# RMS norms behind the products in a two-layer hybrid trunk: raw x transposed in halves, evictions scaled by rstd

## Chip, cores and metric

One Trainium2 chip, one core. The metric is the device time of one launch in microseconds. Before the change the median of three runs is 1464.9 us (1464.04 to 1466.41).

## The reference

x is 256 tokens by 1024 channels, float32. Two layers; each is a mixer (mLSTM heads beside spatial gating), then a channel mixer: a dense SwiGLU in layer 0, eight experts with top-2 routing in layer 1. Each of the four parts starts with an RMS norm.

```python
def rmsnorm(x, g):
    y = x * lax.rsqrt(jnp.mean(x * x, axis=-1, keepdims=True) + EPS)
    return y * g
...
for l in range(DEPTH):
    h = rmsnorm(x, mix_norm_g[l])
    x = x + hybrid_mixer(h, w_in[l], ...)      # proj = h @ w_in; silu(conv(x_m)), gelu(u), gelu(v), sigmoid(o)
    h = rmsnorm(x, ffn_norm_g[l])
    x = x + (swiglu(h, w1, w3, w2) if l == 0 else moe_ffn(h, w_router, w1, w3, w2))
return rmsnorm(x, final_norm_g)
```

All four products with the normed h are linear in it, so a token's factor 1/rms may be applied to h or to the product's result.

## The kernel before

The queues of all engines are written out by hand, with counting semaphores. Tokens are two tiles of 128 (`t`), channels eight blocks of 128 (`k`).

**Products.** Every float32 operand is split into a high part (fp32r, ScalarE: `high13`, `high2`, the copies into `hT_h`) and the remainder (VectorE: `low13`, `low2`, `hT_l`), and each product is three TensorE matmuls (`mm3`, L1187 to L1192). Weights come in items of 1 MB: four k blocks by 512 columns, two items for one set of columns. They land in a ring of seven slots; split parts live in two slots (`s13h`, `s13l`), so `high13(n)` on ScalarE (L562, split at L567) waits until TensorE is done with item n-2, and `low13(n)` (L795) and then `parts13(n)` on TensorE wait behind it. Down-projection weights go the same way in pieces of 128 rows (`high2`, `low2`, two slots).

**A norm** (n = 0: mixer 0, 1: dense, 2: mixer 1, 3: experts). ScalarE squares token tile 0 (L583), VectorE tile 1 (L786) and makes the variance (L790), GpSimd raises it to -0.5 (L475), VectorE multiplies the identity by rstd, `diag` (L811), and TensorE multiplies each block of x with `diag` (L1198), which transposes and scales it at once, eight blocks by two tiles into four PSUM banks. ScalarE evicts each block with the gain as scale (`hT_h`, L592), VectorE takes the remainder (`hT_l`, L823). The engines' `norm` calls stand ahead of all use of h. On TensorE nothing but the norm stands between the last product of one part and the first of the next.

**A mixer** starts with b = its first item. Items b and b+1 (passes a = 0 and 1 over k) give x_m by heads (four heads, banks 4 and 5), b+2 and b+3 v, b+4, b+5 u, b+6, b+7 o, b+8 to b+11 the output product. ScalarE evicts x_m (L610), VectorE runs the convolution on it (L840, L843) for heads 0 and 1, then `low13(b + 3)`, then heads 2 and 3. The output product ends with four calls of `output_product(1, half, t)`, one for each PSUM bank; VectorE adds the banks to x (`add_to_x`, L1005).

**The dense layer** is 11 steps u. In each, items n and n+1 give up and gate columns (bank pair u % 2), then the down product of step u-1 runs block by block (b = 0, 1), each block into all four output banks. ScalarE makes the silu (L692) from PSUM, VectorE multiplies it with the other half in PSUM (L1017), and both split the product (L699, L1022) and the down weights (L574, L800).

**The first loads.** SyncE issues x (L371), eight small parameter loads (L376 to L380; TensorE transposes them at L1373 and the gains come from that), items 0 and 1, the mixer's other parameters (L389 to L396), then all further items.

The router product with its logits (copied by VectorE at L1041 and L1043), the gather (L1452) and the expert steps (L1466 to L1507) follow.

## Time and profile before

| | |
|---|---|
| median of the runs | 1464.9 us |
| span of the profiled execution | 1463.3 us |
| TensorE busy | 1406.3 us |
| VectorE, ScalarE busy | 1150.3, 932.9 us |
| GpSimd busy | 165.6 us |
| DMA, mean | 286 GB/s |

The page is one profiled execution. PE is TensorE's matmuls, PEld its weight loads, DVE VectorE, ACT ScalarE, POOL GpSimd, SP SyncE. The chain of waits follows back from the last instruction what released each step. float32 matmuls appear as two instructions each, transposes and fp32r products as one. Times in the rows count from the span's start.

### The profile page before, as it was taken

The page shows a single profiled execution, that of the slowest core. Times are in us where ns is not written, and L with a number is a line of the kernel's source. Part 1 is how long each engine was busy: PE and PEld are TensorE (multiplying, and loading weights), DVE is VectorE, ACT ScalarE, POOL GpSimd, SP SyncE. Part 2 cuts the span into 40 slices and gives each one's busy share as a digit, 9 for nine tenths or more (in the row PEclk, how much of TensorE's full clock was granted, in tenths as well). Part 3 has the DMA queues.
Part 4 walks back from the last instruction along what each step waited for, and adds up shares of the span by engine and source line. Part 5 has one row for each costly group of instructions (what it writes and reads, how often), then busy time and mean ns, then how long its engine had stood idle before and what let it go on. Part 6 is the DMA issues. An engine that isn't in the chain of part 4 may idle for free.

```text
span 1463.3 us, 21226 instructions
## 1 busy us (share of the span) xinstructions
PE 1406.3 (96%) x7117; PEld 1186.6 (81%) x7117; DVE 1150.3 (79%) x1190; ACT 932.9 (64%) x966; POOL 165.6 (11%) x288
## 2 busy tenths in 40 slices
PE   7998999989979999999999999999999999999995
PEld 6888999988867887888788788878878887887884
DVE  5775554456778898888989889799888989898895
ACT  5545443334547777777777677777777777776773
POOL 0201000002110110111111111111101101111110
PEclk9999999999989999999999999999999999999998
DMA  9446557523328999999899999999999999999981
GB/s 319 152 133 226 188 181 224 186 87 116 125 92 295 360 366 322 358 366 369 304 366 368 320 356 367 332 341 366 365 319 365 365 321 357 365 368 300 366 290 58
DMA packets 317573, 417.94 MB, mean 286 GB/s; under 512 B 16684, under 2 KB 272788, under 8 KB 317524
## 3 DMA queue, kind: packets, MB, share of 16 engines
q1 hardware_dynamic: 282020, 288.05, 60.9%
q0 software_dynamic: 35504, 129.25, 23.1%
q8 instruction: 29, 0.48, 0.1%
q14 instruction: 20, 0.16, 0.0%
HBM read 416.21 MB, written 1.05 MB: 285 GB/s over the span
## 4 chain that ended last, share of the span: by engine, by line
PE 87%; issue 5%; DVE 4%; ACT 2%; SPq 1%; DMA 1%; POOL 0%; DVEq 0%; POOLq 0%; ACTq 0%
PE pb L1490 38%; PE pb L1507 20%; PE pb L1191 20%; PE pb L1452 2%; ACT s13h L567 2%; PE pb L1497 2%; PE pb L1198 1%; DVE s2l L800 1%; PE pb L1273 1%; PE pb L1255 1%; PE pb L1466 1%; DVE s13l L795 1%; DMA w<-in_w_in 1%; DVE x_sb L1115 0%; DVE x_sb L1005 0%
## 5 line engine op out<-in xcount | busy, mean ns | idle before, releaser
L795 DVE TENSOR_TENSOR s13l<-w,s13h 128x2048 fp32r<-128x2048 f32 x270 | 618.8, 2292 | 191.9 <-ACT s13h L567 191.5
L567 ACT ACTIVATE s13h<-w 128x2048 fp32r<-128x2048 f32 x270 | 517.0, 1915 | 216.4 <-PE pb L1490 139.2
L1490 PE MATMUL pb<-s13h,hT_h 128*128 128x512 f32 x896 | 359.5, 401 | 0.0
L1490 PE MATMUL pb<-s13h,hT_l 128*128 128x512 f32 x896 | 350.3, 391 | 0.0
L1490 PE MATMUL pb<-s13l,hT_h 128*128 128x512 f32 x896 | 349.1, 390 | 0.0
L800 DVE TENSOR_TENSOR s2l<-w,s2h 128x1024 fp32r<-128x1024 f32 x246 | 291.3, 1220 | 5.9 <-ACT s2h L574 5.9
L574 ACT ACTIVATE s2h<-w 128x1024 fp32r<-128x1024 f32 x246 | 248.3, 1048 | 11.5 <-PE pb L1507 11.5
L522 POOL DMA_DIRECT2D w<-in_moe_w x224 | 118.9, 531 | 913.1 <-DVE s2l L800 905.1
L1490 PEld LDWEIGHTS pb<-s13h,hT_l 128*128 128x128 f32 x896 | 168.1, 188 | 37.1
L1490 PEld LDWEIGHTS pb<-s13l,hT_h 128*128 128x128 f32 x896 | 168.7, 188 | 32.5
L1490 PEld LDWEIGHTS pb<-s13h,hT_h 128*128 128x128 f32 x896 | 168.2, 188 | 31.9 <-DVE hT_l L1106 0.2
L1507 PE MATMUL pb<-s2h,gT_h 128*128 128x512 f32 x448 | 139.6, 393 | 1.2 <-DVE gT_l L1140 1.2
L1507 PE MATMUL pb<-s2h,gT_l 128*128 128x512 f32 x448 | 138.4, 390 | 0.0
L1507 PE MATMUL pb<-s2l,gT_h 128*128 128x512 f32 x448 | 138.3, 390 | 0.0
L1191 PE MATMUL pb<-hT_h,s13h 128*128 128x256 f32 (+1 forms) x416 | 117.8, 283 | 0.0
L1191 PE MATMUL pb<-hT_h,s13l 128*128 128x256 f32 (+1 forms) x416 | 117.6, 283 | 0.0
L1191 PE MATMUL pb<-hT_l,s13h 128*128 128x256 f32 (+1 forms) x416 | 117.6, 283 | 0.0
L739 ACT ACTIVATE arena<-pb 128x256 f32<-128x256 f32 x112 | 43.2, 385 | 92.3 <-PE pb L1490 92.3
L1507 PEld LDWEIGHTS pb<-s2h,gT_l 128*128 128x128 f32 x448 | 84.1, 188 | 17.9
L1507 PEld LDWEIGHTS pb<-s2l,gT_h 128*128 128x128 f32 x448 | 84.1, 188 | 17.8
L1507 PEld LDWEIGHTS pb<-s2h,gT_h 128*128 128x128 f32 x448 | 82.8, 188 | 18.0 <-DVE gT_l L1140 1.5
L1191 PEld LDWEIGHTS pb<-hT_h,s13h 128*128 128x128 f32 (+1 forms) x416 | 78.9, 190 | 0.3
(224 smaller groups left out, 1453.6 us busy)
## 6 DMA issues: line engine op xcount, KB each, us to landing
w<-in_moe_w SPq DMA_DIRECT2D x448, 512.0 KB
w<-in_moe_w POOLq DMA_DIRECT2D x224, 512.0 KB, 6.6
w<-in_dense_w SPq DMA_DIRECT2D x40, 512.0 KB
w<-in_w_in SPq DMA_DIRECT2D x16, 1024.0 KB
w<-in_dense_w POOLq DMA_DIRECT2D x21, 512.0 KB, 4.9
w<-in_w_out SPq DMA_DIRECT2D x8, 1024.0 KB
w<-in_dense_w SPq DMA_DIRECT2D x4, 384.0 KB
x_sb<-in_x SPq DMA_DIRECT2D x1, 1024.0 KB, 5.1
```

The lines of the kernel that those rows point to most:

```text
L522: pool.dma_start(w2[n][:], moe_w2[0, bass.ds(e, 1), i * P:(i + 1) * P, :] .rearrange("a p d -> p (a d)")).then_inc(w2_rdy[n], 16)
L567: nc.scalar.activation(s13h[:, n % 2], w13_wide[n % R13], ACT.Copy).then_inc(w13_hi, 1)
L574: nc.scalar.activation(s2h[:, m % 2], w2[m % R2][:], ACT.Copy).then_inc(w2_hi, 1)
L739: nc.scalar.activation(m_sil[:, u % 2, :], pb[:, u % 2, 0:UF], ACT.Silu).then_inc(esil_r, 1)
L795: V.tensor_tensor(s13l[:, n % 2], w13_wide[n % R13], s13h[:, n % 2].bitcast(fp32), ALU.subtract).then_inc(w13_lo, 1)
L800: V.tensor_tensor(s2l[:, m % 2], w2[m % R2][:], s2h[:, m % 2].bitcast(fp32), ALU.subtract).then_inc(w2_lo, 1)
L1191: ins = mm(out, x[a], w[b], start=start and i == 0, stop=stop and i == 2)
L1198: ins = mm(pb[:, norm_bank(n) + k // 2, 256 * (k % 2) + P * t:256 * (k % 2) + P * t + P], x_sb[:, t, k * P:(k + 1) * P], diag[:, t, :], st ...
L1452: ins = mm(pb[:, 2 + i, (k % 4) * PASS:(k % 4 + 1) * PASS], xs[:, t, k * P:(k + 1) * P], onehot[:, t, :], start=t == 0, stop=t == NT - 1)
L1490: ins = mm(pb[:, u % 2, :], a[:, x, :], w[:, c % 2, k, :], start=x == 0 and i == 0, stop=x == KD - 1 and i == 2)
L1497: ins = nc.tensor.transpose(pb[:, 6, b * P:(b + 1) * P], m_g[:, u % 2, b * P:(b + 1) * P], ident[:])
L1507: ins = mm(pb[:, 4 + half, :], a[:, b, 0:PASS], w[:, b, half * 512:(half + 1) * 512], start=u == 0 and b == 0 and i == 0, stop=u == NE - 1 ...
```

## The change

- TensorE transposes raw x with the identity (`transpose_x`), half 0 (k 0 to 3) and half 1 (k 4 to 7) apart. Half 0 waits only for the additions into x's first 512 columns. For norms 1 and 3 it stands ahead of the last of the four output products, for norm 2 ahead of the last bank of the last down product; half 1 stands behind the first part of the products of half 0. For norms 1 and 3 the parts of h lie shifted by four blocks (`place`), as the output products still read the other four.
- rstd goes to the results. Where tokens are rows, ScalarE's gelu and sigmoid take it as scale. Where tokens are columns, TensorE spreads it over all partitions (ones x `diag`, `spread_rstd`), ScalarE copies it (`rstd_b`, `copy_rstd`), and VectorE multiplies: x_m is evicted by VectorE now, and in the dense loop VectorE scales the gate half before the silu and the up half, and then multiplies. The logits are scaled by token.
- The last down product goes bank by bank instead of block by block (`last_dense_down`), and waits for both blocks first. VectorE splits the remainders of mixer 1's first two items ahead of the last additions to x. The router's weights are split earlier, in mixer 1.
- SyncE loads x's first half, item 0, x's second half, items 1, 2 and 3, and then the mixer's parameters. The eight small loads go to ScalarE's queue.

The diff, cut (semaphores, buffers and the scales of gelu and sigmoid are left out; its order is that of the file: bank and place, SyncE, ScalarE, VectorE, TensorE):

```diff
+            return 4 * (n % 2)
+
+        def place(n, k):
+
+            return (k + 4) % KD if n % 2 else k
 
...
-            sp.dma_start(x_sb[:], x[0].rearrange("(t p) d -> p t d", p=P)).then_inc(s_x, 16)
-            for name, ap in (("mix_norm_g", mix_norm_g), ("ffn_norm_g", ffn_norm_g),
...
-                sp.dma_start(prm[r:r + n, :], ap.rearrange("l (k p) -> (l k) p", p=P)).then_inc(s_prm, 16)
...
-            load_w_in(0, 0)
+            xt = x[0].rearrange("(t p) d -> p t d", p=P)
+            for a in range(2):
+                sp.dma_start(x_sb[:, :, a * 512:(a + 1) * 512], xt[:, :, a * 512:(a + 1) * 512]).then_inc(s_x[a], 16)
+                load_w_in(0, 0, a)
+            for a in range(2):
+                load_w_in(0, 1, a)
 
...
+            for name, ap in (("mix_norm_g", mix_norm_g), ("ffn_norm_g", ffn_norm_g),
...
+                act.dma_start(prm[r:r + n, :], ap.rearrange("l (k p) -> (l k) p", p=P)).then_inc(s_prm, 16)
...
+            def copy_rstd(n, bank):
+
+                act.wait_ge(rb_ps, n + 1)
+                nc.scalar.activation(rstd_b, pb[:, bank, 0:SEQ], ACT.Copy).then_inc(rb_r, 1)
...
             def mixer(l):
                 b = 2 * w13_item(l, 0)
-                norm(2 * l, b + 1)
+                if l == 0:
+                    squares(0)
+                    high13(0, b)
+                    act.wait_ge(s_prmT, 1)
+                    hT_high(0, 0)
+                    hT_high(0, 1)
+                    high13(0, b + 1)
+                else:
+                    high13(0, b)
+                    high13(0, b + 1)
+                    hT_high(2, 0)
+                    squares(2)
+                    hT_high(2, 1)
+                copy_rstd(2 * l, 7)
                 high13(0, b + 2)
-
-                for i in range(2):
-                    if i == 0:
-                        act.wait_ge(xm_ps, l + 1)
-                    else:
-                        act.wait_ge(s13_used, done13(b + 1))
-                    nc.scalar.activation(xmT[:, 2 * i:2 * i + 2, CW - 1:], pb[:, 4 + i, :]
-                                         .rearrange("p (h s) -> p h s", h=2), ACT.Copy).then_inc(xm_sb, 1)
                 high13(0, b + 3)
...
             mixer(0)
-            norm(1, 2 * w13_item(0, MIX) + 1)
+            hT_high(1, 0)
+            high13(0, 2 * w13_item(0, MIX) + 1)
+            squares(1)
+            hT_high(1, 1)
             for u in range(ND):
 
                 n = 2 * w13_item(0, MIX + u)
+                if u == 0:
+                    copy_rstd(1, 2)
                 if u < ND - 1:
                     high13(0, n + 2)
-                act.wait_ge(s13_used, done13(n + 1))
-                if u >= 1:
-                    act.wait_ge(g_r, u)
-                p = 2 * (u % 2)
-                nc.scalar.activation(d_sil, pb[:, p:p + 2, 0:SEQ], ACT.Silu).then_inc(sil_r, 1)
+                act.wait_ge(da_r, u + 1)
+                nc.scalar.activation(d_sil, d_sil, ACT.Silu).then_inc(sil_r, 1)
                 if u < ND - 1:
                     high13(0, n + 3)
...
-            high13(0, 2 * w13_item(1, 0))
             mixer(1)
-            act.wait_ge(s_small, 64)
-            nc.scalar.activation(wr_h, wr[:], ACT.Copy).then_inc(wrh_r, 1)
-            norm(3, W13_MOE + 1)
+            hT_high(3, 0)
+            hT_high(3, 1)
+            squares(3)
+            act.wait_ge(rstd_r, 4)
+            nc.scalar.activation(xs[:, 0, :], x_sb[:, 0, :], ACT.Copy, scale=rstd[:, 0:1]).then_inc(xs_a, 1)
+            high13(0, W13_MOE + 1)
...
+                    spread_rstd(0)
+                    low13(0, b)
+                    hT_low(0, 0)
+                    hT_low(0, 1)
+                    low13(0, b + 1)
                 V.memset(xmT[:, :, 0:CW - 1], 0.0).then_inc(s_pad, 1)
                 V.memset(v_tok[:, :, :, DH:DH + 1], 1.0).then_inc(s_vone, 1)
                 low13(0, b + 2)
 
+                dve.wait_ge(rb_r, 2 * l + 1)
+                for i in range(2):
+                    if i == 0:
+                        dve.wait_ge(xm_ps, l + 1)
+                    else:
+                        dve.wait_ge(s13_used, done13(b + 1))
+                    V.tensor_tensor(xmT[:, 2 * i:2 * i + 2, CW - 1:], pb[:, 4 + i, :].rearrange("p (h s) -> p h s", h=2),
+                                    rstd_b.unsqueeze(1).to_broadcast((P, 2, SEQ)), ALU.mult).then_inc(xm_sb, 1)
...
                 low13(0, b + 11)
-                for half in range(2):
-                    for t in range(NT):
-                        if t == 0:
-                            dve.wait_ge(wo_ps, 2 * l + half + 1)
-                        else:
-                            dve.wait_ge(s13_used, done13(b + 10 + half))
-                        add_to_x(half, t, half * 2 + t)
-                    if half == 0:
-                        low13(0, b + 12)
-                dve.wait_ge(x_upd, 4 * (2 * l + 1))
+                n = 2 * l + 1
+                dve.wait_ge(wo_ps, 2 * l + 1)
+                add_to_x(0, 0, 0)
+                dve.wait_ge(s13_used, done13(b + 10))
+                add_to_x(0, 1, 1)
+                low13(0, b + 12)
+                hT_low(n, 0)
+                dve.wait_ge(wo_ps, 2 * l + 2)
+                add_to_x(1, 0, 2)
+                dve.wait_ge(s13_used, done13(b + 11))
+                add_to_x(1, 1, 3)
+                if l:
+                    hT_low(n, 1)
+                dve.wait_ge(x_upd, 4 * n)
+                squares(n)
+                if l == 0:
+                    low13(0, b + 13)
+                variance(n)
+                if l == 0:
+                    hT_low(n, 1)
+                    spread_rstd(n)
...
             for u in range(ND):
                 n = 2 * w13_item(0, MIX + u)
                 if u < ND - 1:
                     low13(0, n + 2)
-                dve.wait_ge(sil_r, u + 1)
+                dve.wait_ge(s13_used, done13(n + 1))
                 if u >= 1:
                     dve.wait_ge(gl_r, 2 * u)
                 p = 2 * (u % 2)
-                V.tensor_tensor(d_g, d_sil, pb[:, p:p + 2, SEQ:2 * SEQ], ALU.mult).then_inc(g_r, 1)
+                scale = rstd_b.unsqueeze(1).to_broadcast((P, 2, SEQ))
+                V.tensor_tensor(d_sil, pb[:, p:p + 2, 0:SEQ], scale, ALU.mult).then_inc(da_r, 1)
+                V.tensor_tensor(d_g, pb[:, p:p + 2, SEQ:2 * SEQ], scale, ALU.mult).then_inc(up_rd, 1)
+                dve.wait_ge(up_rd, u + 1)
+                dve.wait_ge(sil_r, u + 1)
+                V.tensor_tensor(d_g, d_sil, d_g, ALU.mult).then_inc(g_r, 1)
                 if u < ND - 1:
                     low13(0, n + 3)
                 for b in range(2):
                     dve.wait_ge(gh_r, 2 * u + b + 1)
                     V.tensor_tensor(gT_l[:, b], d_g[:, b], gT_h[:, b].bitcast(fp32), ALU.subtract).then_inc(gl_r, 1)
                     low2(0, 2 * u + b)
-            for i in range(4):
-                if i < 3:
-                    dve.wait_ge(down_ps, i + 1)
-                else:
-                    dve.wait_ge(s2_used, done2(2 * ND - 1))
+            low13(0, 2 * w13_item(1, 0))
+            low13(0, 2 * w13_item(1, 0) + 1)
+            for i in range(3):
+                dve.wait_ge(down_ps, i + 1)
                 add_to_x(i // 2, i % 2, 4 + i)
+            hT_low(2, 0)
+            dve.wait_ge(s2_used, done2(2 * ND - 1))
+            add_to_x(1, 1, 7)
             dve.wait_ge(x_upd, 8)
+            squares(2)
+            variance(2)
+            hT_low(2, 1)
+            spread_rstd(2)
             mixer(1)
...
-            link(V.tensor_copy(logits, pb[:, 6, 0:NT * E].rearrange("p (t e) -> p t e", t=NT)))
+            for t in range(NT):
+                ins = V.tensor_scalar(logits[:, t, :], pb[:, 1, t * E:(t + 1) * E], rstd[:, t:t + 1], None, ALU.mult)
+            link(ins)
...
-            def norm(n):
-                pe.wait_ge(diag_r, n + 1)
-                for k in range(KD):
+            def transpose_x(n, half):
+
+                if n == 0:
+                    pe.wait_ge(s_x[half], 16)
+                else:
+                    pe.wait_ge(x_upd, 4 * (n - 1) + 2 * half + 2)
+                for k in range(KH * half, KH * half + KH):
                     for t in range(NT):
-                        ins = mm(pb[:, norm_bank(n) + k // 2, 256 * (k % 2) + P * t:256 * (k % 2) + P * t + P],
-                                 x_sb[:, t, k * P:(k + 1) * P], diag[:, t, :], start=True, stop=True)
+                        ins = nc.tensor.transpose(
+                            pb[:, norm_bank(n) + k // 2, 256 * (k % 2) + P * t:256 * (k % 2) + P * t + P],
+                            x_sb[:, t, k * P:(k + 1) * P], ident[:])
                     if k % 2:
                         ins.then_inc(hT_ps, 1)
...
+            def spread_rstd(n, bank):
+
+                pe.wait_ge(diag_r, n + 1)
+                for t in range(NT):
+                    ins = mm(pb[:, bank, t * P:(t + 1) * P], ones_pp[:], diag[:, t, :], start=True, stop=True)
+                ins.then_inc(rb_ps, 1)
...
                 b = 2 * w13_item(l, 0)
-                norm(2 * l)
-
-
+                if l == 0:
+                    transpose_x(0, 0)
                 for a in range(2):
                     w = parts13(b + a)
                     for h in range(H):
+                        if a == 0 and h == 2:
+                            transpose_x(2 * l, 1)
+                        if a == 1 and h == 1:
+                            spread_rstd(2 * l, 7)
...
-                for half in range(2):
-                    for t in range(NT):
-                        output_product(1, half, t)
+                output_product(1, 0, 0)
+                output_product(1, 0, 1)
+                output_product(1, 1, 0)
+                transpose_x(2 * l + 1, 0)
+                output_product(1, 1, 1)
...
+            def last_dense_down(u):
+
+                pe.wait_ge(w2_lo, 2 * u + 2)
+                pe.wait_ge(gl_r, 2 * u + 2)
+                for half in range(2):
+                    c = slice(half * 512, half * 512 + 512)
+                    for t in range(NT):
+                        if half and t:
+                            transpose_x(2, 0)
+                        ts = slice(t * P, (t + 1) * P)
+                        for b, r in dense_blocks(u):
+                            ins = mm3(pb[:, 4 + 2 * half + t, :], (gT_h[0:r, b, ts], gT_l[0:r, b, ts]),
+                                      (s2h[0:r, b, c], s2l[0:r, b, c]), start=False, stop=b == 1)
+                            if half and t:
+                                ins.then_inc(s2_used, 1)
+                        if not (half and t):
+                            ins.then_inc(down_ps, 1)
...
             for u in range(ND):
+                if u == 1:
+                    pe.wait_ge(rb_r, 2)
                 if u >= 2:
-                    pe.wait_ge(g_r, u - 1)
+                    pe.wait_ge(up_rd, u - 1)
...
+                        if u == 0 and b == 1:
+                            if a == 0:
+                                transpose_x(1, 1)
+                            else:
+                                spread_rstd(1, 2)
...
-            dense_down(ND - 1)
+            last_dense_down(ND - 1)
 
             mixer(1)
 
-
-            norm(3)
             pe.wait_ge(wrl_r, 1)
             for k in range(KD):
+                if k == KH:
+                    transpose_x(3, 1)
```

## Rows read from the trace of the kernel before

**Rows 1.** The page's part on engines: busy time, share, instructions.

```profile
PE 1406.3 (96%) x7117; PEld 1186.6 (81%) x7117; DVE 1150.3 (79%) x1190; ACT 932.9 (64%) x966; POOL 165.6 (11%) x288
```

**Rows 2.** Waits of TensorE, 0 to 440: total us, times, longest.

```profile
PE pb L1198 <- DVE arena L811: 12.2, 4, 3.8
PE pb L1373 <- DMA prm<-in_b_sp: 7.9, 1, 7.9
PE pb L1438 <- DVE arena L1055: 2.5, 1, 2.5
```

**Rows 3.** Windows of 1 us: busy (count) by engine, granted clock, DMA.

```profile
13.00:14.00 1.00, 1.00 (x7) 1.00 (x7) 1.00 (x2) 0.77 (x2) 0.00 (x0) 1.00 1.20 290
17.00:18.00 1.00, 1.00 (x10) 1.00 (x10) 0.29 (x2) 0.86 (x1) 0.00 (x0) 1.00 0.95 155
117.00:118.00 1.00, 1.00 (x7) 1.00 (x6) 0.00 (x0) 0.30 (x1) 0.64 (x2) 0.50 0.88 303
431.00:432.00 1.00, 0.72 (x4) 0.72 (x4) 0.26 (x3) 0.20 (x1) 0.00 (x0) 0.50 0.00 0
```

**Rows 4.** Chain of waits, 300 to 345: start, duration, what, count.

```profile
302.42 3.92 PE pb L1191 x15
...
312.19 6.41 PE pb L1198 x32
318.59 11.52 PE pb L1191 x96
330.11 0.44 PE pb L1240 x4
330.55 10.92 PE pb L1191 x48
```

**Rows 5.** Timeline, 0 to 15: start, duration, engine, line, operation, [idle before].

```profile
6.06 1.06 ACT L583 ACTIVATE xs<-x_sb 128x1024 f32<-128x1024 f32 x1 [3.86 <-DMA x_sb<-in_x]
...
7.25 0.20 ACT L584 ACTIVATE ss<-ss 128x1 f32<-128x1 f32 x1
...
7.85 0.40 PE L1373 MATMUL pb<-ident,prm 104*128 104x104 f32 x1 [7.85 <-DMA prm<-in_b_sp]
...
9.74 1.91 ACT L567 ACTIVATE s13h<-w 128x2048 fp32r<-128x2048 f32 x1 [2.29 <-DMA w<-in_w_in]
...
11.56 0.82 ACT L592 ACTIVATE hT_h<-pb,prmT 128x256 fp32r<-128x256 f32 x2
11.76 2.29 DVE L795 TENSOR_TENSOR s13l<-w,s13h 128x2048 fp32r<-128x2048 f32 x1 [2.53 <-ACT s13h L567]
...
13.96 1.26 DVE L823 SCALAR_TENSOR_TENSOR hT_l<-pb,prmT,hT_h 128x256 fp32r<-128x256 f32 x3
...
14.94 0.36 PE L1191 MATMUL pb<-hT_h,s13h 128*128 128x256 f32 x1
```

**Rows 6.** Timeline, 96 to 146, VectorE and ScalarE.

```profile
106.19 1.28 DVE L1005 TENSOR_TENSOR x_sb<-x_sb,pb 128x512 f32<-128x512 f32 x2
...
132.89 0.60 ACT L692 ACTIVATE arena<-pb 128x512 f32<-128x512 f32 x1 [2.48 <-PE pb L1191]
```

**Rows 7.** Chain of waits, 0 to 125.

```profile
27.20 0.42 DVE arena L840
...
31.05 2.21 DVE s13l L795
...
100.71 11.41 PE pb L1191 x48
...
115.87 5.46 PE pb L1198 x32
```

**Rows 8.** Timeline, 285 to 352, VectorE.

```profile
303.79 1.23 DVE L800 TENSOR_TENSOR s2l<-w,s2h 128x1024 fp32r<-128x1024 f32 x1 [0.52 <-ACT s2h L574]
```

**Rows 9.** Chain of waits, 285 to 440.

```profile
404.51 11.36 PE pb L1191 x48
```

**Rows 10.** Timeline, 400 to 450, VectorE.

```profile
428.03 0.40 DVE L1041 COPY arena<-pb 8x256 f32<-8x256 f32 x1
```

More of the change, by code:

```diff
@@ L198, in trunk @@
         pb = ctx.enter_context(nc.psum_tensor("pb", [P, 8, 512], fp32))
-        s_x = sem("x_loaded")
+        s_x = [sem(f"x_half_loaded_{i}") for i in range(2)]
         s_prm = sem("params_loaded")
@@ L398, in _ @@
             load_mixer_params(0)
-            for i in range(1, 4):
-                load_w_in(0, i)
+            for i in range(2, 4):
+                for a in range(2):
+                    load_w_in(0, i, a)
             load_w_out(0)
@@ L411, in _ @@
             for i in range(4):
-                load_w_in(1, i)
+                for a in range(2):
+                    load_w_in(1, i, a)
             load_w_out(1)
@@ L782, in _, with squares @@
             V = nc.vector
-            def variance(n):
+            def squares(n):
                 link(V.tensor_tensor_reduce(out=xs[:, 1, :], in0=x_sb[:, 1, :], in1=x_sb[:, 1, :],
@@ L801, in low2, with spread_rstd @@
                                 ALU.subtract).then_inc(w2_lo, 1)
-            def norm(n, item):
-                if n == 0:
-                    dve.wait_ge(s_x, 16)
-                variance(n)
+            def spread_rstd(n):
                 dve.wait_ge(rstd_r, n + 1)
@@ L812, in norm, with hT_low, mixer @@
                 ins.then_inc(diag_r, 1)
-                if n == 0:
+            def hT_low(n, half):
+                g, l = ("ffn_norm_g", "mix_norm_g")[n % 2 == 0], n // 2
+                for i in (2 * half, 2 * half + 1):
+                    dve.wait_ge(hTh_r, 4 * n + i + 1)
+                    for k in (2 * i, 2 * i + 1):
+                        V.scalar_tensor_tensor(out=hT_l[:, place(n, k), :],
+                                               in0=pb[:, norm_bank(n) + i, 256 * (k % 2):256 * (k % 2) + 256],
+                                               scalar=col(g, l * KD + k), in1=hT_h[:, place(n, k), :].bitcast(fp32),
+                                               op0=ALU.mult, op1=ALU.subtract).then_inc(hTl_r, 1)
+            def mixer(l):
+                b = 2 * w13_item(l, 0)
+                if l == 0:
+                    dve.wait_ge(s_x[0], 16)
+                    dve.wait_ge(s_x[1], 16)
+                    squares(0)
+                    variance(0)
                     dve.wait_ge(s_prm_ps, 1)
@@ L816, in norm @@
                     dve.wait_ge(s_prmT, 1)
-                g, l = ("ffn_norm_g", "mix_norm_g")[n % 2 == 0], n // 2
-                if n % 2 == 0:
-                    low13(0, item - 1)
-                for i in range(4):
-                    dve.wait_ge(hTh_r, 4 * n + i + 1)
-                    for k in (2 * i, 2 * i + 1):
-                        V.scalar_tensor_tensor(out=hT_l[:, k, :], in0=pb[:, norm_bank(n) + i, 256 * (k % 2):256 * (k % 2) + 256],
-                                               scalar=col(g, l * KD + k), in1=hT_h[:, k, :].bitcast(fp32),
-                                               op0=ALU.mult, op1=ALU.subtract).then_inc(hTl_r, 1)
-                if item is not None:
-                    low13(0, item)
-            def mixer(l):
-                b = 2 * w13_item(l, 0)
-                norm(2 * l, b + 1)
+                    spread_rstd(0)
[3 more added lines that the diff above has]
+                    low13(0, b + 1)
                 V.memset(xmT[:, :, 0:CW - 1], 0.0).then_inc(s_pad, 1)
@@ L1165, in _ @@
             dve.wait_ge(x_moe, last_step * NT + 2 * NT)
+            squares(4)
             variance(4)
@@ L1375, in _ @@
             mixer(0)
-            norm(1)
             def dense_blocks(u):
@@ L1388, in dense_down @@
                     pe.wait_ge(gl_r, 2 * u + b + 1)
-                    last = u == ND - 1 and b == 1
                     for half in range(2):
```

93 lines of the change are left out of this document (50 added, 43 removed).

## The prediction

> **What bounds the kernel now.** TensorE: 96% of the span [rows 1]. I read the first page for that, then TensorE's waits up to 440 us, then the chain of waits and the timelines around the four norms. After 440 us the change touches nothing: one expert step repeats eight times on TensorE, and what comes before moves that part without altering it. In front of it TensorE waits for four scaled diagonals, 12.2 us in all, the longest 3.8, and 7.9 us for the small parameters at the start [rows 2]. A long wait costs a second time: in the microsecond from 117, after an idle of 3.8 us, the granted clock is 0.50, and it is 0.50 at 431, behind a wait of 2.5 us [rows 2, 3]; that is 1.2 against 2.4 GHz. At the very start the records say 1.00, but the diagonal matmuls run at the slow rate (7 in a microsecond, as at 117), and only the products after them run fast (10) [rows 3].
>
> The prices, all from rows. A product with 256 columns takes 0.12 us (96 in 11.52), one with 512 columns 0.23 us (48 in 10.92), at half clock twice that; a transpose of 128x128 takes 0.11 us (four in 0.44), so that a half of x is eight, 0.88 us, where both halves took 6.41 us as diagonal matmuls [rows 4]. ScalarE's split of a weight item takes 1.91 us, VectorE's remainder 2.29, each of ScalarE's evictions of x 0.41, VectorE's low part of one 0.40 [rows 5]; an addition to x 0.64 us, the silu 0.60 [rows 6].
>
> **The start (norm 0).** x's second half now lands behind a 1 MB weight item, where all of x was there at 6.06 and that item at 9.74 [rows 5]; the same 2 MB are asked for without eight small loads between. I take 8.7 (bounds 6.1 and 9.8). ScalarE's squares and read-outs took from 6.06 to 7.45, 1.4 us: done at 10.1. The split of item 0, 12.0. VectorE's remainder 14.3, the first low part of x 14.7: TensorE begins there, against 14.94 [rows 5]. The diagonal is off the path and nothing is won, since it ran beside the split of item 0.
> Then the new order costs. The transposes of half 1 stand behind heads 0 and 1 of the first pass, 24 products: 2.9 us fast, 5.8 slow. TensorE has been idle since its first transposes, so they begin slow; I take 4.7, thus 19.4. One bank of transposes 0.44, four evictions 1.7, and only then ScalarE splits item 1 (its call stands behind `hT_high(0, 1)`): 23.4; its remainder 25.8. TensorE has finished pass 0 at 23.2 and stands still until then. Before, pass 1 began at 14.94 + 48 x 0.12 = 20.7. Cost 5.1 us (3.3 with the clock high from the start, 6.6 if it stays low through both heads).
> After that ScalarE waits for the spread rstd, which TensorE makes behind head 0 of pass 1 (1.44, and four passes of float32, 0.44 to 0.8 at the rates of [rows 4]; I take 0.44, the clock being high in full work), copies it (0.4), and splits item b+2, and VectorE takes its remainder: 1.9 + 0.4 + 1.9 + 2.3 = 6.5 us behind the start of pass 1. TensorE comes at 6.6: no stall. But VectorE now also evicts the two banks of x_m, 2 x 0.65, between that remainder and the convolution; from the first convolution instruction at 27.20 to the remainder of b+3 at 31.05 are 3.85 us, and that remainder, which lies on the chain, takes 2.2 [rows 7]. So b+3 comes 1.3 us later. A product of PSUM with a broadcast row is not in the trace: bounds 0.6 (the silu from PSUM) and 1.0, nearest the addition's 0.64 [rows 6]. **Start: +6.4 us (+4.6 to +7.9).**
>
> **Norm 1, before the dense layer.** Before: the last output products run from 100.71 for 11.41 us, the diagonal matmuls end at 115.87 + 5.46 = 121.3 [rows 7], and the first two items (96 products) at 132.9, as the silu behind them shows [rows 6]. Each quarter of output products is 2.85. Now: third quarter to 109.3, transposes of half 0 to 110.2, last quarter to 113.0. x is complete 0.7 later. ScalarE's high parts of half 0 are ready at 111.5, VectorE's low parts at 112.4, so TensorE starts the dense block at 113.0. Block 0 of pass 0 ends at 115.9, transposes 116.8, block 1 119.7. ScalarE meanwhile: split of item b+13 from 113.0 to 114.95, squares and read-outs to 116.4, high parts of half 1 to 118.1; VectorE's low parts 119.1. No stall. Pass 1 with the spread (0.44) ends at 125.9. Here a new wait: ScalarE's copy of rstd waits for the spread at 123.0, and the split of item b+14 stands behind it, though its slot was free at 119.7: 123.0 + 0.4 + 1.9 + 2.3 = 127.6. TensorE waits 1.7. The old point at 132.9 is now 127.6: **-5.3 us (-6.5 to -3.5)**. The next item is ready 0.3 us before TensorE wants it.
> In the dense loop VectorE gets two products from PSUM more in each of 11 steps, 1.3 us, and the silu waits for the first. TensorE has 5.5 us of down products (24 at 0.23) and 5.8 of the next item behind the end of a step; VectorE's remainder of the second next item is ready after 0.7 + 0.6 + 1.9 + 2.3 = 5.5: hidden. Without that cover each step would cost up to 1.3.
>
> **Norm 2, before mixer 1.** The last down products now want both blocks' weights and gates at once, because they go bank by bank. Before, block 0 of them began at 302.42 [rows 4], and the remainder of block 1 ended at 303.79 + 1.23 = 305.0 [rows 8]. TensorE waits 2.6 us, new. VectorE then has two remainders of mixer 1's items ahead of the additions: ScalarE's splits end at 305.7 and 307.6, VectorE at 307.9 and 310.1, the additions at 310.8, 311.5 and 312.1. TensorE has done three of four banks at 309.3, waits 2.2 for x's first half, transposes it (312.4), and ends the last bank at 313.75. The first low part is there at 313.2: mixer 1 starts at 313.75, against 318.59 [rows 4]. Heads 0 and 1 to 316.6, transposes to 317.5, heads 2 and 3 to 320.4 (low parts of half 1 at 319.7), pass 1 with the spread to 326.6, against 330.11 [rows 4]: 3.5 won. Then, as at the start, two evictions ahead of the convolution: 326.9 + 1.3 + 3.8 + 2.3 = 334.3, where TensorE comes for b+3 at 332.5: 1.8 given back. **Norm 2: -1.7 us (-3.5 to +1).**
>
> **Norm 3, before the router.** Output products from 404.51 [rows 9]: second quarter to 410.2, third 413.05, transposes 413.95, last 416.8, x complete 417.5. Router k 0 to 3 to 418.3, transposes 419.2, high parts of half 1 at 419.6 and 420.45, low parts to 421.3. Squares 422.6, variance 422.8, GpSimd's power 423.6, xs 424.8, and there the copy of the logit rows begins, which began at 428.03 [rows 10]. The logits are scaled in two instructions instead of copied in one, +0.1. **-3.1 us (-4 to -2).**
>
> **The sum.** +6.4 - 5.3 - 1.7 - 3.1 = -3.7 us. The profiled execution's span is 1463.3; that gives 1459.6. The median of the runs shown is 1464.9, 1.6 above the span, so 1461.2. The terms at their bounds reach from -9 to +3.
>
> The clock, row first: four transposes took 0.44 us in full work [rows 4]. The Trainium skill ("TensorE: Matmul & The Clock Gate", Part 4: PE-mode transpose) gives about 275 ns for one in a kernel's context, and says that it does not count as busy for the clock as a product does. By its price a half costs 2.2 us and not 0.88, and over six halves on the path the sum would be about 8 us worse, 1469. The row stands against the price; on the clock the slow matmuls of the start [rows 3] neither confirm nor deny it.
>
> **Rivals.**
> (1) The clock (chance 0.25). The change makes new stalls of 1.7 to 2.6 us in three places. A wait of 2.5 us had 0.50 behind it [rows 2, 3]. 32 passes at 0.11 are 3.5 us, and at a partly slow clock they took 5.46 and 6.41 [rows 4, 7]: a slow stretch costs some 2 us. Two of them: +0.3, 1465.2. Against it: each stall stands in full work.
> (2) The start is cheaper (0.15): x early and the clock high, +4.2 instead of +6.4: 1459.
> (3) Slower, by the parameters (0.07). They go to ScalarE's queue and share the 16 DMA engines with 5 MB that SyncE has asked for first. They were there at 7.85 [rows 5] and now have until 11.4, as the split of item 0 ends at 12.0; each microsecond later delays everything. At 18.2 they cost 6.8, and the kernel is 0.2% slower, 1468. The Trainium skill ("DMA: Bandwidth & Descriptors", Queues, rings and completion order) has each DMA engine go round its queues packet by packet, which speaks against so late a landing.
> (4) Slower transposes (0.06). At 0.2 us each, the rate of the 32 passes in 6.41 us [rows 4], six halves cost 4.3 more: 1465.5.
> (5) The gain does not arrive (0.05): the saved norms come back as waits for the next split weights, 1464.9.
>
> **How the numbers follow.** The forecast has 0.42, from 1458.9 to 1463.5. 0.2% is 2.9 us, about what a measurement of this kernel can tell from no change. Faster by more: 0.35 of the forecast and all of rival 2, 0.50. Slower: part of 1, 3 and 4, 0.12. Between: 0.38. The range 1456 to 1466.5 leaves out the tails of 2, 3 and 4.
>
> **What would show it.** Right: no idle over 1 us between the last output product and the dense products; a wait of TensorE for the remainder of item 1 of 2 to 4 us near 23 to 27 us; one for item b+14 of 1.7; one of 2.6 ahead of the last down products and about 2 ahead of the transposes behind them; one for b+3 of 1 to 2 in both mixers; the expert steps unchanged. Wrong: a first product after 17 us, VectorE's remainders late in the dense loop, or 0.50 in the stretches around the new stalls.

## The result and the profile after

The changed kernel takes 1475.6 us (median of four runs, 1474.1 to 1477.3), the kernel before, run beside it, 1465.7 (four runs, 1464.0 to 1467.2): a ratio of 1.0061 [1.0044, 1.0077]. It is slower by about 10 us, where 3.7 faster was forecast. The profiled executions have spans of 1475.2 and 1463.3; the 11.9 us between them are what is explained here.

The first page of the changed kernel, engines and the granted clock by slices:

```profile
PE 1409.9 (96%) x7065; PEld 1184.5 (80%) x7065; DVE 1164.1 (79%) x1215; ACT 930.9 (63%) x965; POOL 164.7 (11%) x288
...
PEclk9999999979899999999999999999999999999997
```

TensorE's busy time was 1406.3 [rows 1]. It does less work now, and is busy for 3.6 us longer: a first hint that its instructions, not only its waits, have become longer. The page hides that in its 96%; slice 9 (295 to 332 us) shows it with a 7.

TensorE's waits up to 450 us (us in total, times, longest):

```profile
PE pb L1460 <- DMA prm<-in_b_sp: 9.7, 1, 9.7
PE pb L1259 <- DVE s13l L825: 6.9, 4, 2.5
PE pb L1259 <- DVE hT_l L846: 6.6, 2, 5.6
PE pb L1538 <- DVE arena L1106: 3.3, 1, 3.3
PE pb L1259 <- DVE s2l L830: 2.7, 1, 2.7
...
PE pb L1259 <- DVE hT_l L1024: 1.9, 2, 1.0
```

The 12.2 us for scaled diagonals [rows 2] are gone, and what has come in their place (`s13l`, `hT_l`, `s2l`) is smaller behind the start: 1.9 us at norm 1, 2.7 before the last down products, 1.4 in mixer 1, 1.0 in the router product. The wait for the logit rows (L1538), 0.6 before, is now 3.3, as the norm's own wait ahead of it is gone. The start has 5.6 and two waits for the remainders of items 1 and b+3.

The milestones of both traces give the sections. Each is the start of a group of products in the timeline, but for 309.98, the start of the wait ahead of the last down products:

| section | forecast | measured |
| --- | --- | --- |
| start, to the first q and k product (38.90 -> 49.81) | +6.4 | +10.9 |
| gate products of mixers 0 and 1, slow for longer | 0 | +1.7, +2.0 |
| norm 1 (100.71 to 132.87 -> 113.31 to 140.25) | -5.3 | -5.2 |
| dense loop | 0 | +0.2 |
| norm 2 (302.42 to 341.30 -> 309.98 to 354.27) | -1.7 | +5.4 |
| norm 3 (404.51 to 434.07 -> 419.46 to 445.74) | -3.1 | -3.3 |
| everything behind | 0 | +0.2 |

They add up to the 11.9. Norm 2 is told first, since it turned a gain into a loss. The chain there, start and length in us, in the kernel after:

```profile
304.98 5.01 PE pb L1259 x22
...
310.34 1.05 ACT s2h L574
...
311.41 1.24 DVE s2l L830
...
312.69 9.15 PE pb L1259 x18
321.85 1.90 PE pb L1270 x8
323.75 7.54 PE pb L1259 x30
331.29 0.87 PE pb L1270 x8
332.17 4.31 PE pb L1259 x36
```

The wait for block 1's remainder is 2.7 us, as the prediction had it. Then 18 products of 512 columns take 9.15 us, 0.51 each, eight transposes 1.90, and 30 products of 256 columns 7.54, 0.25 each: twice the prices of [rows 4]. At 331.3 the next eight transposes take 0.87, 36 products 4.31: full rate again. The granted clock, in stretches of 1 us (for each engine the busy time and, in brackets, the instructions that ran in it; the first number behind POOL's is the clock):

```profile
313.00:314.00 1.00, 1.00 (x4) 0.31 (x2) 0.79 (x1) 1.00 (x2) 0.47 (x1) 0.58 0.40 160
320.00:321.00 1.00, 1.00 (x3) 0.70 (x3) 0.00 (x0) 0.00 (x0) 0.00 (x0) 0.50 0.97 356
329.00:330.00 1.00, 1.00 (x7) 1.00 (x6) 0.02 (x1) 0.00 (x0) 0.72 (x1) 0.50 0.00 0
331.00:332.00 1.00, 1.00 (x12) 1.00 (x10) 0.00 (x0) 0.23 (x1) 0.00 (x0) 1.00 0.00 0
```

TensorE runs at 1.2 GHz from 313.0 to 330.1, 17 us, with no idle on it. The kernel before has a slow stretch of 6.8 us here, under its diagonals. Up to 450 us the clock is 0.50 for 37.5 us before and 54.6 after (a last stretch near the end of the kernel, where TensorE has little left to do, is left out). That is 17 us more at half rate. If TensorE works in all of it, it loses 8.5 us, most of the 11.9; that is an estimate.

The chain at the start of the kernel after:

```profile
2.04 7.87 DMA x_sb<-in_x
...
9.98 1.28 ACT L593
...
11.28 1.16 ACT xs L593 x2
...
12.56 1.90 ACT s13h L567
...
14.49 2.29 DVE s13l L825
16.79 0.41 DVE hT_l L846
...
17.32 5.46 PE pb L1259 x24
...
25.01 1.81 ACT s13h L567
...
26.84 2.30 DVE s13l L825
...
29.19 2.42 PE pb L1259 x12
```

The piece at 9.98 is ScalarE's function table load (1.28 us). Before it ran at 0.92, under the loads of x. Now it goes with the first square, behind the wait for x. That is not because ScalarE's queue now issues the parameters' DMAs: in e3 below it issues none, and the load still stands behind the wait, at 6.44. What e3 shares with the change is that the first square waits for two semaphores, one for each half of x; that this is the cause was not tested.

At norm 1 nothing of the sort happens (output products, dense block, transposes, dense block, transposes, pass 1):

```profile
113.31 8.64 PE pb L1259 x36
121.95 0.87 PE pb L1270 x8
122.82 5.61 PE pb L1259 x36
128.43 0.87 PE pb L1270 x8
129.30 5.75 PE pb L1259 x48
```

### The profile page after: what moved, and what is told of

Its sections match the earlier page's. It is cut to its first block, busy times and chain, and to the rows that moved or that the text cites. A ratio compares the mean times of both kernels' runs of the same rounds, so it can differ in the third digit from the quotient of the medians.

```text
span 1475.2 us, 21157 instructions
## 1 busy us (share of the span) xinstructions
PE 1409.9 (96%) x7065; PEld 1184.5 (80%) x7065; DVE 1164.1 (79%) x1215; ACT 930.9 (63%) x965; POOL 164.7 (11%) x288
## 4 chain that ended last, share of the span: by engine, by line
PE 87%; issue 5%; DVE 4%; ACT 3%; DMA 1%; DVEq 0%; POOLq 0%; POOL 0%; SPq 0%; ACTq 0%
PE pb L1595 38%; PE pb L1259 21%; PE pb L1612 20%; PE pb L1557 2%; ACT s13h L567 2%; PE pb L1602 1%; DVE s13l L825 1%; PE pb L1358 1%; DVE s2l L830 1%; PE pb L1340 1%; PE pb L1571 1%; DMA x_sb<-in_x 1%; DVE x_sb L1182 0%; PE pb L1270 0%; DVE arena L885 0%
## 5 line engine op out<-in xcount | busy, mean ns | idle before, releaser
L574 ACT ACTIVATE s2h<-w 128x1024 fp32r<-128x1024 f32 x246 | 248.5, 1050 | 11.5 <-PE pb L1612 11.5
L1259 PE MATMUL pb<-hT_h,s13h 128*128 128x256 f32 (+1 forms) x416 | 121.0, 291 | 9.9 <-DVE hT_l L846 5.6
```

The lines of the kernel that those rows point to most:

```text
L574: nc.scalar.activation(s2h[:, m % 2], w2[m % R2][:], ACT.Copy).then_inc(w2_hi, 1)
L1259: ins = mm(out, x[a], w[b], start=start and i == 0, stop=stop and i == 2)
```

## The experiments

Times are medians beside runs of the kernel before on the same chip, whose medians were 1466.2 (e1 to e4), 1464.7 (e5, v1, v2, b0) and 1466.6 (e6, e7, v3, a1). Two of them are second executions of the two kernels. b0_before is the kernel before, unchanged:

> The kernel before, unchanged, for a second trace. If the slow stretch behind the gate products (3.4 us in mixer 0, 6.8 in mixer 1 in its first trace, 6.8 and 10.2 in the changed kernel) depends on the kernel: the same 3.4 and 6.8 again. If it is a matter of when the clock's state is looked at: other lengths, with the program the same.

One execution, 1464.9 us, span 1463.3, with slow stretches at the same places within 3 us, but that the one at 68 is missing and the one at 116 twice as long. a1_after is the changed kernel, unchanged:

> The changed kernel, unchanged, beside the others on one chip, for a second trace. If the slow stretch of 17 us at norm 2 belongs to the kernel, it is there again from about 313; if it was a single execution's, it is shorter and the time still 1475.

1474.3 us, 1.0051 [1.0029, 1.0073], and again 17.1 us at half clock from 313. So the long stretch comes back, but perhaps not in every execution: one of the seven runs of a1, which has no trace, took 1468.2 us at a mean granted clock of 0.984, while the other six and the four of the result took 1473.2 to 1477.3 at 0.975 to 0.981.

### Norm 2: the clock, or the order of the products?

**e1_fill_stall** puts three float32 products of 512 columns, whose bank nobody reads, into the stall ahead of the last down products. They change no result.

```diff
+                for _ in range(3):
+                    mm(pb[:, 3, :], ident[:], x_sb[:, 0, 0:512], start=True, stop=True)
                 pe.wait_ge(w2_lo, 2 * u + 2)
                 pe.wait_ge(gl_r, 2 * u + 2)
```

> The changed kernel, with three float32 products of 512 columns (constants and x into a bank that is free) put into the new stall of 2.7 us ahead of the last down products; they take about 0.87 us each at full clock, so they end where the stall ends and nothing waits longer. Theory C (the stall turns TensorE's clock down, and most of what norm 2 lost is work at half clock): the slow stretch of 17 us that starts at 313 disappears or shrinks to 7 us or less, the last down products take 4 us for three banks in place of 9, and the kernel is 4 to 8 us faster than the changed one, ratio to before 1.001 to 1.003. Theory W (the loss is the waits and the order of the calls; the clock would be slow with or without the stall): granted clock 0.5 from about 313 to 330 as in the changed kernel, time within 1 us of it, ratio 1.006.

1469.7 us, 1.0023 [1.0011, 1.0034]. The fillers and the product behind them in the timeline, the chain from the transposes on, and one microsecond of the clock:

```profile
311.53 2.74 PE L1484 MATMUL pb<-x_sb,ident 128*128 128x512 f32 x6
314.40 0.50 PE L1259 MATMUL pb<-s2h,gT_h 128*128 128x512 f32 x1
```

```profile
320.67 1.09 PE pb L1270 x8
321.76 4.67 PE pb L1259 x30
```

```profile
316.00:317.00 1.00, 1.00 (x5) 0.48 (x3) 1.00 (x1) 0.70 (x1) 0.00 (x0) 1.00 0.47 160
```

The clock stays at 1.00. The same 18 products now take 5.42 us (314.40 to 319.82) and the 30 of mixer 1 4.67, against 9.15 and 7.54. They begin 1.7 us later than without fillers, because in this execution the slow stretch of mixer 0 was 10.2 us long and not 6.8; yet the first q and k product of mixer 1 comes 4.9 us earlier (349.40 against 354.27). More work on the engine that bounds the kernel made it faster, so the slow products were the clock's doing, and the new order has no cost of that size in itself. It is one trace, but all twelve runs of e1 agree with it: 1466.5 to 1471.0 us, at mean granted clocks of 0.981 to 0.984.

**e2_by_block** keeps the transposes but takes the last down products block by block again, so that the stall does not arise, and puts VectorE's remainders of mixer 1 behind the first two additions and behind the last.

```diff
-                pe.wait_ge(w2_lo, 2 * u + 2)
-                pe.wait_ge(gl_r, 2 * u + 2)
-                for half in range(2):
...
+                for b, r in dense_blocks(u):
+                    pe.wait_ge(w2_lo, 2 * u + b + 1)
+                    pe.wait_ge(gl_r, 2 * u + b + 1)
+                    for half in range(2):
...
-            low13(0, 2 * w13_item(1, 0))
-            low13(0, 2 * w13_item(1, 0) + 1)
-            for i in range(3):
+            for i in range(2):
                 dve.wait_ge(down_ps, i + 1)
                 add_to_x(i // 2, i % 2, 4 + i)
+            low13(0, 2 * w13_item(1, 0))
```

> The changed kernel, with the last down product block by block as before (x's first half is transposed ahead of the last bank of block 1), and with VectorE's two remainders of mixer 1 behind the first two and behind all additions to x. Theory C: no stall over 1 us between 305 and 330, no slow stretch, mixer 1's first product some 9 us after the last down product begins; 9 to 13 us faster than the changed kernel, ratio to before 0.997 to 1.000. Theory W: only the waits go, 2.7 + 0.5 us, the slow stretch stays: 3 to 4 us faster, ratio 1.003 to 1.004.

1467.4 us, 1.001 [1.0001, 1.002]. Its chain:

```profile
311.00 3.94 PE pb L1261 x15
...
316.35 2.20 DVE s13l L825
...
319.69 3.14 PE pb L1261 x24
322.83 0.87 PE pb L1272 x8
323.70 4.31 PE pb L1261 x36
```

A wait of 1.3 us is left ahead of mixer 1, and no slow stretch. Norm 2 now gains 3.9 us against the kernel before, where the change lost 5.4 (from 310.8 to the first q and k product at 345.80). By the times it is 8 us faster than the changed kernel, a little less than the 9 to 13 expected; the slow stretch of mixer 0 is 10.2 us here, not 6.8.

### The start: the loads, the order, the slow heads

**e3_old_loads** has the loads in the order before, the parameters on SyncE's queue, and all else as changed.

```diff
-                load_w_in(0, 0, a)
-            for a in range(2):
-                load_w_in(0, 1, a)
...
+                sp.dma_start(prm[r:r + n, :], ap.rearrange("l (k p) -> (l k) p", p=P)).then_inc(s_prm, 16)
...
+            load_w_in(0, 0, 0)
+            load_w_in(0, 0, 1)
...
-            for i in range(2, 4):
+            for i in range(1, 4):
```

> The changed kernel with the first loads in the order of before: all of x first (in two halves), the eight parameter loads on SyncE's queue, items 0 and 1, the mixer's parameters, then items 2 and 3. Theory L (the load order costs the start): x is there at about 6 in place of 10, the first product is bound by item 0 at 9.7 and starts at about 14.7 in place of 17.3; 2.5 us faster than the changed kernel, ratio to before 1.0045. Theory O (the order of the calls and a cold TensorE cost the start, the loads do not matter): pass 1 still starts 12 us after the first product, and the time stays within 1 us of the changed kernel. Both can hold: then 2 to 3 us faster, with pass 1 at 26.5.

1472.7 us, 1.0052 [1.0035, 1.0069]. The first product is at 14.95, as before, and the first q and k product 2.3 us earlier than with the change (47.50). ScalarE's table load, at 6.44, ends here before item 0 is there, so it costs nothing. So the loads, with the table load behind them, cost 2.3 of the 10.9, and the order of the work with its slow products the rest. In the times alone e3, e4 and e5 can't be told from the changed kernel, as their intervals overlap its 1.0061 [1.0044, 1.0077]; what each does at the start is read from its trace.

**e4_split_first** lets ScalarE and VectorE split item 1 ahead of the parts of x's second half.

```diff
                     hT_high(0, 0)
-                    hT_high(0, 1)
                     high13(0, b + 1)
+                    hT_high(0, 1)
...
                     hT_low(0, 0)
-                    hT_low(0, 1)
                     low13(0, b + 1)
+                    hT_low(0, 1)
```

> The changed kernel, where ScalarE splits item 1 ahead of the high parts of x's second half and VectorE takes that remainder ahead of its low parts, in mixer 0 only. Theory O: TensorE's wait of 2.5 us for the remainder of item 1 (26.7 to 29.2) goes, pass 1 starts at 26.7, and the kernel is 2 to 3 us faster than the changed one, ratio to before 1.0045. If the start is bound by the loads alone: no change beyond 0.5 us.

1471.9 us, 1.0047 [1.0031, 1.0064]. Its chain:

```profile
18.13 5.46 PE pb L1259 x24
23.59 1.01 PE pb L1270 x8
24.60 4.32 PE pb L1259 x36
28.92 0.46 PE pb L1280 x4
```

TensorE has no wait between its first product and the convolution; the 2.5 us ahead of pass 1 are gone, and with them the slow stretch from 29.5 to 32.9. The first q and k product is 3.1 us earlier.

**e5_fill_start** has the three fillers behind the first transposes, where TensorE waits 5.6 us.

```diff
                 if l == 0:
                     transpose_x(0, 0)
+                    for _ in range(3):
+                        mm(pb[:, 5, :], ident[:], x_sb[:, 0, 0:512], start=True, stop=True)
```

> The changed kernel, with three float32 products of 512 columns (identity and x into a free bank) right behind the first transposes of x, in the 5.5 us in which TensorE is idle before its first product. Theory C (the first 24 products run at half clock, 5.46 us in place of 2.9, because transposes and idle stand ahead of them): heads 0 and 1 of pass 0 take 2.9 to 3.5 us, the transposes of half 1 and with them the split of item 1 and pass 1 come 2 to 2.5 us earlier, ratio to before 1.0045. If the first products are slow for another reason (the low parts of x, the loads still running): 5.5 us as in the changed kernel, ratio 1.006.

1471.4 us, 1.0041 [1.0027, 1.0055]:

```profile
17.31 3.15 PE pb L1259 x24
20.45 0.45 PE pb L1270 x4
26.67 1.96 PE pb L1259 x12
```

Heads 0 and 1 take 3.15 us instead of 5.46, and the gain arrives in full at pass 1 (26.67 against 29.19), because the chain runs over the transposes behind them. One thing in e4 and e5 was not foreseen. Neither touches norm 2, and yet the stretch there is 10.2 us long in both profiled executions, not 17.1. Whether their edits did it isn't shown: e5's own runs go from 1467.9 us at a mean granted clock of 0.981, the profiled one, to 1475.8 at 0.975. The length hangs on more than the stall; on what, stays open.

### Versions

**v1_reordered** joins e2 with a new start: item 0 asked for ahead of x, both halves of x transposed at once, ScalarE's table loaded by an empty square behind the DMA issues, the squares and the spread rstd behind the splits. The copies of rstd stand behind the next split in both stages.

```diff
-                    squares(0)
+                    act.wait_ge(s_const, 1)
+                    nc.scalar.activation(spare[:], ident[0:1, 0:1], ACT.Square)
                     high13(0, b)
                     act.wait_ge(s_prmT, 1)
                     hT_high(0, 0)
                     hT_high(0, 1)
                     high13(0, b + 1)
+                    squares(0)
...
+                high13(0, b + 2)
                 copy_rstd(2 * l, 7)
-                high13(0, b + 2)
...
                     transpose_x(0, 0)
+                    transpose_x(0, 1)
```

> The changed kernel with its order mended: item 0 is loaded ahead of x, both halves are transposed at once at the start, the squares stand behind the split of item 1, ScalarE's function table is loaded ahead of the first wait, each copy of rstd stands behind the split that it held up, and norm 2 as in the run by block. Worked out from the traces: start 1 us better than before the change (10 better than the changed kernel), norm 1 -7, norm 2 -4.5, norm 3 -3.3, together -15 against before; some 3 us back for longer slow stretches behind the gate products: ratio to before 0.990 to 0.993. If the gain of norms 1 and 3 is not there but was only moved: ratio 0.997 or more.

1453.2 us, 0.9918 [0.9904, 0.9932]: 11.5 us faster than the kernel before. Its chain at the start:

```profile
10.20 0.41 PE pb L1467
10.61 3.41 PE pb L1276 x16
14.02 8.04 PE pb L1265 x60
22.06 0.44 PE pb L1286 x4
22.51 4.33 PE pb L1265 x36
```

The first q and k product is at 39.16, 0.3 behind the kernel before (38.90), where 1 us of gain was expected, and that of mixer 1 at 329.98 against 341.30. The table load runs at 4.64, and the waits for item b+14 and before pass 1 are gone. So the idea of the change, norms off TensorE's path, is worth some 11 us if no wait comes back in its place.

**v2_conv_split** takes the remainder of b+3 between two heads of the convolution, against the wait in both mixers.

```diff
+                    if h == 0:
+                        low13(0, b + 3)
                     if h == 1:
-                        low13(0, b + 3)
```

> The same, and VectorE takes the remainder of item b+3 between the convolutions of heads 0 and 1 in place of behind head 1, and that of b+4 behind the copies of q and k. If TensorE's wait for b+3 (1.1 us in mixer 0, 1.4 in mixer 1) is what VectorE's two evictions of x_m cost: the wait goes in both mixers and the time falls by 1 to 2.5 us against the run without it. If VectorE's work up to the gate product is the bound: the wait moves there, and nothing changes.

1455.4 us, 0.993 [0.9912, 0.9948]. The wait for b+3 is gone, and 1.2 us of wait stand before the gate products instead: VectorE bounds that stretch in either order. No gain; the interval overlaps v1's.

**e6_gate_split** goes by v1 and puts products of u, of the next weight item, between the two halves of the gate products, which have 8 columns each and under which the longest slow stretch of each mixer begins. **e7_fill_router** goes by v1 and fills the router's two waits (3.3 and 2.6 us) with three and two fillers. **v3_both** has both.

```diff
+                    if t == 0:
+                        tokenwise(2, 0, 0, pb[:, 0, :])
                 ins.then_inc(gate_ps, 1)
-                tokenwise(2, 0, 0, pb[:, 0, :])
+                tokenwise(2, 0, 1, pb[:, 1, :])
                 pe.wait_ge(gate_r, l + 1)
...
-                tokenwise(2, 0, 1, pb[:, 1, :])
```

> The reordered kernel, with the gate product of a mixer (24 float32 products of 8 columns, 5.4 us at full clock) cut in two: 12 wide products of the next weight item stand between token tile 0 and tile 1, 12 more behind tile 1. No work is added or left out. Theory C (the narrow products turn the clock down, 6.8 us behind them in mixer 0 and 10.2 in mixer 1): the slow stretches at 49.5 and 339.5 go or shrink to 3.4, each stretch of 3.4 us less gives 1.7 us back, 3 to 6 us faster than the reordered kernel, ratio to before 0.988 to 0.990. If the slow stretch there is not of the narrow products' making: same stretches, time within 1 us, ratio 0.992.

> The reordered kernel, with three float32 products of 512 columns into a free bank in TensorE's wait of 3.3 us for the logit rows and two in its wait of 2.6 us for the picked experts. Theory C: the slow stretch of 10.2 us from 415 goes or shrinks to 3.4; the gather takes 3.6 us in place of 5.7 and nothing else changes: 2 to 3 us faster than the reordered kernel, ratio to before 0.990. If the fillers only stand in the way: up to 3 us slower, ratio 0.994.

> The reordered kernel with the cut gate product and the fillers at the router. If the two gains are of separate stretches they add up: 5 to 9 us faster than the reordered kernel, ratio to before 0.985 to 0.988. If the clock only falls elsewhere instead: 0.990 to 0.992.

| kernel | median us | ratio to before | 0.50 stretches: from, us |
| --- | --- | --- | --- |
| v1 | 1453.2 | 0.9918 [0.9904, 0.9932] | 49.5 6.8; 339.5 10.2; 363.5 3.4; 415 10.2 |
| e6 | 1451.2 | 0.9899 [0.9874, 0.9924] | 49.5, 56.5, 305.5, 343, 350, 363.5 3.4 each; 415 10.2 |
| e7 | 1450.6 | 0.9897 [0.9871, 0.9922] | 49 10.2; 72.5, 308 3.4; 346 6.8; 366, 424.5 3.4 |
| v3 | 1450.2 | 0.990 [0.9874, 0.9925] | 54, 303, 340.5, 347.5, 419 3.4 each |

In e6 the gates' stretches break into pieces (6.8 becomes twice 3.4, 10.2 twice 3.4), and in e7 the router's 10.2 us become 3.4. But new stretches stand elsewhere, and in sum the clock is 0.50 for 30.7 us in v1, e6 and e7 alike; only v3 has less, 17.1. e6 is 2 us faster than v1 where 3 to 6 were expected, e7 2.6 where 2 to 3 were. v3 came out at 0.990, where 0.985 to 0.988 were expected of two gains that add up, and 0.990 to 0.992 of a clock that only falls elsewhere. The intervals of all four overlap, so what these add to v1 isn't resolved; v3 has the lowest median, 1.0% below the kernel before.

## Why the prediction was wrong

The forecast was 1461.2 us with a range to 1466.5, and a chance of 0.12 for slower. It missed in two terms and in how it priced a rival.

**Norm 2, -1.7 forecast, +5.4 measured: the step that failed is the clock behind the stall.** The stall itself was right in place and size (2.6 forecast, 2.71 measured). The three banks behind it were to be done at 309.3 as the prediction counts, 4.3 us after the stall; they took 9.15. Rival 1 named the mechanism, and named this wait as one of its places, but priced a slow stretch at some 2 us from the stretches that the trace before shows. This one held 17.1 us at half rate, by estimate 8.5 us lost, four times the price. "Each stall stands in full work" was no argument: of the three new stalls the clock fell behind this one and behind the 2.5 us at the start, and not behind the 1.9 us for item b+14 (norm 1 came out at -5.2). Nor is the drop sure to end while TensorE works without a pause. e1 shows the cause by itself, and e2 that the term is a gain of 3.9 without the stall. The late first half of x, forecast as a 2.2 us wait ahead of the transposes, did not show at all, as the slow banks covered it; in e1, with fast banks, it is 0.85.

**The start, +6.4 forecast, +10.9 measured.** Four steps were short. x's second half landed at 10.0 and not 8.7, just outside the bound of 9.8 by which item 0 had been there. ScalarE's table load, hidden at 0.92 before, stood behind the wait for x, 1.28: the prediction took ScalarE's queue to begin with the square and had no term for the load. Together they make the first product 17.32 instead of 14.7. Heads 0 and 1 took 5.46, near the bound of 5.8 and not 4.7. Pass 1 came at 29.19 where 25.8 was forecast, and behind its wait of 2.5 us the clock fell again for 3.4 us, which makes up the last 1.1. The wait for item 1 itself and its place (24.9 for ScalarE's split, 2.5 us of idle), and b+3's (1.1 forecast as 1.3), were as described.

The Trainium skill ("TensorE: Matmul & The Clock Gate", Part 4: PE-mode transpose) says that a transpose does not count as busy for the clock in the way a product does. No run here tests that by itself: at the start the products ran at 0.23 us each behind eight transposes and a wait of 5.6, and e5, where they ran at 0.13, fills the wait with products and leaves the transposes. Its price of about 275 ns for a transpose is not what these rows have: in a stream, eight took 0.87 us at full clock and 1.90 at half, 0.11 and 0.24 each; the first was the prediction's price.

**The gate products, 0 forecast, +3.7 measured.** The prediction had no term for the mixers' insides, since no edit touches them. Their slow stretches grew from 3.4 to 6.8 and from 6.8 to 10.2 us. What lengthened them isn't shown. Both traces of the kernel before have 3.4 and 6.8, and every trace with the change, but those of e6 and v3, has 6.8 or 10.2 in either mixer, v1 too, without the change's longest stall. e6 shows only that work between the gate products breaks them up.

**What held.** Norm 1 was -5.3 against -5.2 with its new wait of 1.9 (1.7 forecast) where it was put: ScalarE's copy of rstd ahead of the split of b+14, gone in v1. Norm 3 was -3.1 against -3.3, the dense loop 0 against +0.2, the wait for b+3 in mixer 1 1.8 against 1.4. The parameters (rival 3) landed at 9.66, later than the 7.85 before and in time. Rivals 2, 4 and 5 did not come about.

**The chances.** With a chance of 0.25 on the clock and a price of 2 us for each stretch, the range could not reach 1475. All the rows for a better price stood in the trace before: slow stretches of 6.8 us, one of them under the diagonals of this very place, where the product rate halves. 6.8 us at half clock is 3.4 for each new stall, and with three of them the upper end would have been 1461.2 + 10.2 = 1471: still short of it, but on the side of slower.

## What to carry to other kernels

Where TensorE bounds a kernel, as here, a new wait of 2 to 3 us costs its own length and perhaps a stretch at half clock of 3 to 17 us behind it. Look at the granted clock of every stretch, not only at waits, count 1.7 to 8.5 us (half of the stretches seen here) for each new stall as a case of its own, and reorder so that no wait arises (e2, v1), or fill it with products nobody reads (e1, e5) where it can't be avoided. When the first waits of an engine change, ask what ran there unseen: here a table load went from hidden to the path, and an empty activation ahead took it off again (v1). And compare slow stretches over several executions: a single trace shows one outcome of several.

## What the runs showed of the hardware

- Half clock lasted 17.06 us with TensorE busy in every microsecond, in both profiled executions of the changed kernel and in e3's; with three products of 512 columns in the 2.7 us ahead of it, it is gone (e1).
- The stretches' lengths come in steps: 3.4, 6.8, 10.2 and 17.1 us, in all kernels here up to 450 us.
- They are not the same in all executions. b0 and the first trace are of one kernel, and the stretch near 115 is 6.8 us in one and 3.4 in the other. e4 and e5 change only the start, and the stretch near 310 is 10.2 us in their traces; whether the edits or the executions make the difference isn't shown.
- At the start the records give a granted clock of 1.00 while the products run at the slow rate (7 in the microsecond from 18, against 10 in [rows 3] once the engine runs fast).

The row for that, from the stretches of the kernel after:

```profile
18.00:19.00 1.00, 1.00 (x7) 1.00 (x7) 0.35 (x1) 0.00 (x0) 0.00 (x0) 1.00 1.20 289
```
